# Early page loads shared out anew among three queues, and score banks in two fixed pairs, in a hybrid decoder step

**Profiler page.** How to read it: one execution, slowest core, us unless ns; L and a number is a source line. 1 busy time by engine, 2 the same in 40 slices (tenths; PEclk the granted TensorE clock), 3 DMA queues, 4 the chain that set the end, 5 groups by cost and what they waited for, 6 DMA issues and landing times. The chain is left out here.

```text
span 938.5 us, 15988 instructions
## 1 busy us (share of the span) xinstructions
PE 889.5 (95%) x5481; PEld 668.1 (71%) x5481; DVE 492.1 (52%) x1077; ACT 322.1 (34%) x705; POOL 195.6 (21%) x249
## 2 busy tenths in 40 slices
PE   8899999999999989999989988999999998989998
PEld 6676778888777778777867865566665655767784
DVE  4775253445335565443045577767676755373522
ACT  4322021113122244233144565565564643211100
POOL 1222222333102221113432011101101031552000
PEclk8999999999999999999999599999999999999999
DMA  8405902000532020414974601000000045978721
GB/s 272 136 24 91 254 2 89 2 1 1 197 158 61 1 90 18 130 34 117 233 164 106 157 16 32 23 1 24 23 1 23 1 130 172 240 228 285 215 83 50
DMA packets 89054, 91.14 MB, mean 97 GB/s; under 512 B 27693, under 2 KB 67421, under 8 KB 88613
## 3 DMA queue, kind: packets, MB, share of 16 engines
q1 hardware_dynamic: 72914, 71.47, 25.7%
q0 software_dynamic: 4256, 10.28, 4.0%
q10 hardware_dynamic: 11804, 8.38, 3.0%
HBM read 75.51 MB, written 23.49 MB: 105 GB/s over the span
## 5 line engine op out<-in xcount | busy, mean ns | idle before, releaser
L938 PE MATMUL ps<-w_high,x_high 128*128 128x512 f32 (+1 forms) x512 | 200.0, 391 | 2.4 <-DVE w_low L670 2.4
L940 PE MATMUL ps<-w_high,x_low 128*128 128x512 f32 (+1 forms) x512 | 194.2, 379 | 0.0
L939 PE MATMUL ps<-w_low,x_high 128*128 128x512 f32 (+1 forms) x512 | 194.0, 379 | 0.0
L938 PEld LDWEIGHTS ps<-w_high,x_high 128*128 128x128 f32 x512 | 97.1, 190 | 30.5 <-issue 12.1
L940 PEld LDWEIGHTS ps<-w_high,x_low 128*128 128x128 f32 x512 | 96.8, 189 | 18.3
L939 PEld LDWEIGHTS ps<-w_low,x_high 128*128 128x128 f32 x512 | 97.1, 190 | 16.1
L444 POOL TENSOR_TENSOR stats<-stats,small 128x8 f32<-128x8 f32 (+3 forms) x35 | 41.7, 1190 | 212.0 <-DVE stats L722 157.4
L1782 PE MATMUL ps<-k_high,q_stack 128*128 128x512 f32 (+3 forms) x192 | 76.1, 400 | 7.5 <-DVE a_stats L1668 7.1
L1782 PEld LDWEIGHTS ps<-k_high,q_stack 128*128 128x128 f32 x192 | 39.1, 203 | 44.8 <-DVE a_stats L1668 20.2
L1824 PE MATMUL ps<-weights_turned,v_nat 128*64 128x512 f32 x264 | 70.8, 617 | 0.0
L1783 PE MATMUL ps<-k_low,q_stack 128*128 128x512 f32 (+3 forms) x192 | 66.5, 354 | 0.0
(11 more groups left out here) (344 smaller groups left out, 1495.3 us busy)
## 6 DMA issues: line engine op xcount, KB each, us to landing
w_raw<-in_w_in SPq DMA_DIRECT2D x48, 256.0 KB, 4.0
tmp_skew<-tmp_table SPq DMA_DIRECT2D x8, 576.0 KB
bias_full<-tmp_skew SPq DMA_DIRECT2D x8, 512.0 KB, 6.4
w_out_raw<-in_w_out SPq DMA_DIRECT2D x16, 256.0 KB, 4.3
y_rows_in<-tmp_y SPq DMA_DIRECT2D x8, 512.0 KB, 4.9
x_rows<-in_x_prompt SPq DMA_DIRECT2D x8, 512.0 KB, 6.0
out_y_prompt<-out_rows SPq DMA_DIRECT2D x8, 512.0 KB, 6.0
x_tile<-in_x_prompt SPq DMA_DIRECT2D x6, 512.0 KB, 3.9
```

Of the source, the lines that this page charges most:

```text
L938: nc.tensor.matmul(out, x_part(t, k, False), s.wh[:, k, 0:w], start=(k == 0), stop=False)
L939: nc.tensor.matmul(out, x_part(t, k, False), s.wl[:, k, 0:w], start=False, stop=False)
L940: ins = nc.tensor.matmul(out, x_part(t, k, True), s.wh[:, k, 0:w], start=False, stop=(k == KT - 1))
```

**Starting point.**

- median of three runs: 939.05 us
- profiled execution: its own time, span: 940.18 us, 938.5 us
- TensorE matmul, weight load: 889.5 us (95%), 668.1 us (71%)
- VectorE, ScalarE, GpSimd: 492.1 us (52%), 322.1 us (34%), 195.6 us (21%)
- mean granted TensorE clock: 0.978
- last zn tile of the prompt projected, at: 470 us
- compression, prompt attention begin, at: 476 us, 519 us

**Reference program.**

```python
def compress(rows, pe, w1, w2):
    b, l, h, d = rows.shape
    nc = l // CMP_BLOCK
    blocks = rows.reshape(b, nc, CMP_BLOCK, h, d) + pe[None, None, :, None, :]
    flat = blocks.transpose(0, 1, 3, 2, 4).reshape(b, nc, h, CMP_BLOCK * d)
    return jax.nn.silu(flat @ w1) @ w2
```

```python
    logits = jnp.einsum('bqhgd,bkhd->bqhkg', qg, k).astype(jnp.float32) * ATTN_SCALE + bias.astype(jnp.float32)[None]
    p = masked_softmax(logits, valid[None, :, None, :, None])
    o = jnp.einsum('bqhkg,bkhd->bqhgd', p.astype(v.dtype), v)
```

**Patch.** For every unit SyncE, ScalarE and GpSimd used to issue 2, 3 and 3 pages; now these are 3, 2 and 3 for even units and 2, 3 and 3 for odd ones. Thirteen units are loaded early instead of eleven, and most of them one tile sooner. ScalarE and SyncE issue the loads of tile 0 after that tile's SiLU and store, not ahead of them. The score units take the two banks of a fixed pair, in turn, whatever their width, so that unit u waits for unit u - 2. The matmuls that `keep_clock` issues write bank 1.

```diff
-                    load_pages(engine, s, io, u, some, loaded)
+                    load_pages(engine, s, io, u, some[u % 2], loaded)
...
                         if t == 0:
                             sp.wait_ge(table_in, 16)
                             sp.wait_ge(w_low, KT * (g + 1))
-                            early_loads(sp, SP_PAGES, t, s.pages_in)
                         sp.wait_ge(silu, NT + t + 1)
                         landed = s.zn_last if t >= TT - 1 else st_stored[slot]
                         sp.dma_start(io["zn"][r0:r0 + n, :], s.st[0:n, slot, :]).then_inc(landed, 16)
-                        if t:
-                            early_loads(sp, SP_PAGES, t, s.pages_in)
+                        early_loads(sp, SP_PAGES, t, s.pages_in)
...
-                        act.wait_ge(table_in, 16)
-                        act.wait_ge(w_low, KT * (g + 1))
-                        early_loads(act, ACT_PAGES, t, s.pages_in)
                     evac(i)
-                    if KIND[g] == "zn" and t:
+                    if KIND[g] == "zn":
+                        if t == 0:
+                            act.wait_ge(table_in, 16)
+                            act.wait_ge(w_low, KT * (g + 1))
                         early_loads(act, ACT_PAGES, t, s.pages_in)
...
-SP_PAGES, ACT_PAGES, POOL_PAGES = range(0, 2), range(2, 5), range(5, 8)
-EARLY = [[0, 1], [2, "w1k"], [3], [4, 5], [6], [7, 8], [9], [10], []]
-FREED_BY = {"w1k": 0, 4: 1, 5: 1, 6: 2, 7: 2, 8: 3, 9: 3, 10: 4}
-LAST_UNITS = range(11, 2 * B)
+SP_PAGES, ACT_PAGES, POOL_PAGES = (range(0, 3), range(0, 2)), (range(3, 5), range(2, 5)), (range(5, 8), range(5, 8))
+EARLY = [[0, 1], [2, "w1k"], [3, 4], [5, 6], [7, 8], [9, 10], [11], [12], []]
+FREED_BY = {"w1k": 0, 4: 1, 5: 1, 6: 2, 7: 2, 8: 3, 9: 3, 10: 4, 11: 4, 12: 6}
+LAST_UNITS = range(13, 2 * B)
...
-    banks_of, room_after, last_user, at = [], [], [-1] * 4, 0
-    for u, (_, _, _, n) in enumerate(units):
-        wide = 2 if P * n > 512 else 1
-        at = -(-at // wide) * wide % 4
-        banks_of.append((at, at + wide))
-        room_after.append(max(last_user[at:at + wide]) + 1)
-        last_user[at:at + wide] = [u] * wide
-        at += wide
...
-                pair = s.ps[:, banks_of[u][0]:banks_of[u][1], :].rearrange("p a c -> p (a c)")
+                pair = s.ps[:, 2 * (u % 2):2 * (u % 2) + 2, :].rearrange("p a c -> p (a c)")
...
-                if room_after[u] >= 1:
-                    pe.wait_ge(biased, room_after[u])
+                if u >= 2:
+                    pe.wait_ge(biased, u - 1)
...
-                b0 = banks_of[u][0]
+                b0 = 2 * (u % 2)
...
-                    keep_clock(nc, s.ps[:, 3, :], s.qs[:, 0, 0:P], s.qs[:, 1, 0:512], 6)
+                    keep_clock(nc, s.ps[:, 1, :], s.qs[:, 0, 0:P], s.qs[:, 1, 0:512], 6)
...
-            keep_clock(nc, s.ps[:, banks_of[n_u - 2][0], :], s.qs[:, 0, 0:P], s.qs[:, 1, 0:512], 12)
+            keep_clock(nc, s.ps[:, 1, :], s.qs[:, 0, 0:P], s.qs[:, 1, 0:512], 12)
```

More of the change, by code:

```diff
@@ L1180, in turn_pages @@
     if i % 2 == 0:
-        by_pool = PAGES - 4 if u in LAST_UNITS else len(POOL_PAGES)
+        by_pool = PAGES - 4 if u in LAST_UNITS else len(POOL_PAGES[u % 2])
         pe.wait_ge(s.pages_in[u], 16 * (PAGES - by_pool))
```

**Predicted.** TensorE, busy 95% of the span, was taken to set the pace, so its added waits count: 939.05 + 2.4 (pages) + 2 (scores) = 943.4 us, range 940.0 to 947.5.

**After the run.** The edit cost 1.7% of the run time.

The changed kernel takes 955.1 us (median of 4 runs, 952.45 to 956.54) against 938.85 us of the kernel before beside it: ratio 1.0171, 95% interval 1.0143 to 1.02, some 16 us slower. The profiled execution took 956.26 us, its span is 954.6 us.

A forecast was written before the change was run, and what follows sets the result against it.

The forecast's parts named there:

- 2.4 us for the page loads: End of the projection: GpSimd's two more units move the first keep from 476.06 to about 478.4, +2.4 us.
- 2 us for the score banks: Attention's first four query tiles: scores start later behind the block scores, 0.5 us for each tile, +2 us.
- SyncE also gets 33 pages in place of 22 and may end near 474 to 478, which hides under GpSimd: End of the projection: SyncE's added early pages cost nothing, as GpSimd ends later, at about 477.9.
- an end of GpSimd at 477.9 and the first copy 0.5 us later: Projection's end: six more GpSimd pages at 1.14 us, 6.8 us, end at about 477.9; first keep at about 478.4.
- 7.1 us of waits for VectorE's bias: Attention scores: waits of 7.1 us even with four units in flight; most of that pace is VectorE's own and stays.
- from tile 4 on the banks change nothing: Attention from tile 4: nothing changes, as TensorE already ran only two units ahead of VectorE after tile 3.
- loading two units earlier could bring nothing: After the projection: fewer remaining pages buy nothing, as TensorE does not wait for pages there; units 13 to 15 come in time.

**Why the prediction was wrong.**

It forecast a slower kernel, which came true, but 4.4 us of loss (943.4 us, 940.0 to 947.5) where 16.2 us were measured (955.1 us). Both places of the loss were named, but both were sized too low: 2.4 us for the page loads, where they alone cost 10.5, and 2 us for the score banks, where they alone cost 5.7.

- **The main cause: the page loads, by SyncE's issue time, with GpSimd's close behind it.** With the score banks put back the page loads alone cost 10.5 us (948.72 against 938.2). SyncE issues 33 early pages where it issued 22, each at 0.7 to 1.1 us and 31.1 us in all where it was 18.0, between the stores of the gate tiles that close the projection; its last store left at 483.19 us, not 474.58, and the compression's first copy came at 484.75, not 476.06. In a kernel that differs only in fixed page numbers on SyncE, and so no register read there, most pages cost it some 0.5 us and the last store left at 473.75, although the transfers were as many and as large. That kernel still took 955.02 us: its first copy came only 3.3 us earlier, held by a second gate (below), and its finish took 2.3 us more in the profile. With eleven early units again, not thirteen, the first copy came at 478.05 and the kernel took 949.73 us.
- **The step that failed: "SyncE also gets 33 pages in place of 22 and may end near 474 to 478, which hides under GpSimd".** SyncE ended at 483.6, behind GpSimd. The extra pages were priced too low, and the loop between engines was left out: SyncE issued the store of the gate path's tile 6 6.4 us after its SiLU, behind five pages; ScalarE then waited 5.79 us for that store before it could work on the last tile; and that tile's store came 3.2 us after its SiLU, behind three pages of the thirteenth unit.
- **GpSimd: the issue time was nearly right, the distance to the block's end was not.** The block ends for all engines together. Forecast were six more pages, an end of GpSimd at 477.9 and the first copy 0.5 us later; its last issue ended at 476.96. But in the kernel with SyncE relieved the block ended 3.5 us after GpSimd's last issue (477.86 to 481.37), with no other engine computing or issuing loads. So GpSimd's part, inferred by that elimination, is 5.4 us of later start (476.06 to 481.42), not 2.4; in the full change it lies hidden under SyncE. The kernel before had little room: GpSimd's end at 471.0 and 3.5 us make 474.5, and the block ended at 475.5 by SyncE.
- **A loss that the sum had no term for: half clock in the compression.** It took 45.1 us in place of 42.7 at a granted clock of 0.88, not 0.97. It was 45.0 to 45.5 us in all six kernels with all or a part of the new page loads and 41.9 to 42.7 in the two without. Work for TensorE through all but 1.8 us of the wait before it didn't change that (45.0 us), so the long wait isn't needed for it; the reason is open.
- **The score banks: the place was right, the size was not.** Forecast were 0.5 us in each of the first four query tiles, 2 us. The banks alone cost 5.7 us (943.8 against 938.08). The forecast took the kernel before's 7.1 us of waits for VectorE's bias as a sign that its pace already held those four tiles; but only 0.4 us of them lie there, and 6.7 us in later tiles, where nothing changed. With two units in flight TensorE waited 8.4 us for it in the four tiles. Not all of that is lost, as other waits shrank: TensorE's idle time in tiles 0 to 4 rose from 9.2 to 11.8 us (stretch less busy time), and the other 3.2 us are longer busy time, part of it at half clock. The loss sits in tiles 1 and 2, 3.3 and 3.2 us.
- **Right:** from tile 4 on the banks change nothing (35.8 us in tile 4 with the banks alone, as before; tiles 5 to 7 151.8 us in every kernel), and TensorE has no wait for pages in the compression, before or after, so loading two units earlier could bring nothing.

The Trainium skill, "DMA: Bandwidth & Descriptors", section "Issuing engines are not separate DMA queues", says that issuing from several engines saves only the sequencer's time to initiate a transfer, "which is usually small relative to the DMA itself". Here it was not small, and the measurement decides: a page took SyncE 1.1 us to issue (5.47 us for five) and 2.2 to 3.4 us from issue to landing (the medians of the queues before, from 420 to 520 us). That initiating is what an engine pays for fits the trace: with SyncE's issue time cut from 31.1 to 17.4 us for its 33 pages, and as many transfers, its last store left 9.4 us earlier. Leaving the register read out saved about 0.5 us a page (4.74 less 2.37 us for five).

**What to carry to other kernels.**

A queue that both loads ahead and stores what the next stage waits for has to be added up as an engine of its own: count its instructions times their price with everything that they need (the register read too), and ask which store stands behind which loads. Read every engine's distance to the end of a block from a trace in which it comes last, not from its last instruction. Where one engine is seen to set the end, look at who is second, for taking the first away is worth only the distance between them (3.3 us of 8.7 here).

**What the runs showed of the hardware.**

- Where SyncE's last store did not explain the end of the block, the block ended 3.5 and 4.0 us after GpSimd's last load issue (477.86 to 481.37 with fixed page numbers on SyncE, 477.90 to 481.92 with the page split of before). In the changed kernel, where SyncE came last, the next block's first instruction on SyncE came 0.6 us after its last store's issue ended (483.56 to 484.18).
- A 64 KB page took SyncE 0.7 to 1.1 us to issue with its number read from the page table and in most batches 0.5 us with a fixed number.
- TensorE's granted clock fell to half in the compression whether TensorE had stood still for 10.2 us before (the changed kernel) or had worked at a granted clock of 1.00 through all but 1.8 us of that wait. What decides it is open.
- The unchanged finish took 144.9 to 148.8 us between profiles, at a mean granted clock of 1.00 to 0.98.
